# Rope's halves swapped by transfers, the gated heads' norm between attention items, and a transposed factor in the triangular inverse

## The chip, the cores and the metric

One core of one Trainium2 chip. The time is the device time of one execution in microseconds (us). TensorE (PE) multiplies into 8 PSUM banks, VectorE (DVE), ScalarE (ACT) and GpSimd (POOL) work elementwise, and SyncE (SP) issues the transfers.

## What is computed

Two transformer blocks in a row, on 256 tokens of width 1024, all in f32. The change touches four pieces of them.

```python
def _apply_rope(x, cos, sin):
    half = x.shape[-1] // 2
    x1, x2 = xf[..., :half], xf[..., half:]
    return jnp.concatenate([x1 * c - x2 * s, x2 * c + x1 * s], axis=-1)
...
    Tm = lax.linalg.triangular_solve(A + eye, jnp.broadcast_to(eye, A.shape),
                                     left_side=True, lower=True, unit_diagonal=True)
...
    o = _rmsnorm(o, norm_w) * jax.nn.silu(zf)
...
    s = jnp.einsum('bqhs,bqh->bqs', jax.nn.relu(s), wib)
    s = jnp.where(key_pos <= posb, s, -jnp.inf)
    _, idx = lax.top_k(s, topk)
```

The first block has two branches. One is a gated delta rule: 8 heads, chunks of 64 tokens, each chunk with the inverse of a unit lower triangular matrix, and the heads' output normed and gated (`_rmsnorm(o) * silu(z)`). The other is sparse attention: 8 index heads of width 64 score the keys, the best 64 of each query are kept, and 8 heads of width 128 with 2 key heads attend to them; queries and keys of both kinds go through rope. The branches are gated, added and followed by an MLP. The second block has a convolutional layer with a dense feed-forward part and a layer 1 with 12 heads of width 64, whose rope turns only 16 of the 64 dimensions, followed by experts.

## The kernel before

**Products.** Activations lie transposed: features on the 128 partitions, tokens along the columns (256, or 272 with 16 leading tokens, `T`). A weight is loaded by SP in blocks of 1 MB into a ring of 6 slots (`sp_blocks`), ACT copies the rounded high part of a block (`act_high`, line 410), and DVE subtracts it to have the low part (`dve_low`, line 425). POOL makes the low part of two blocks alone, the last two of the attention's queries (`pool_low`, line 431). PE runs three products per tile and 128 rows of depth (`mm3`, lines 435 to 437). An fp32 product that isn't split, as the rotations and the inverse's, is one instruction in the program and two records in the trace; a transpose is one record.

**Order.** Each engine's list is written by hand, and each engine works through its own list in order. Events order them among each other: `q.did(event)` raises one, `q.wait_ge(event)` holds the engine's whole list until it is there. The eight banks are taken in turn (`B.take`): whoever takes a bank waits until its last contents have been read (`B.drop`). SP's list is a loop over the weight blocks with other transfers put in at given block numbers (function `sp`).

**The inverse.** Twelve steps (`steps`: b = 16, 32, 64 by four groups of four matrices) keep a block triangular factor twice, as `D` and as its transpose `DT`. A step masks (POOL, line 1374), multiplies the masked matrix with `D` (`pe_inverse_a`, line 1344), copies the result to `Ys` (ACT, line 1390), and then multiplies for `DT` (line 1352) and, if b < 64, for `D` (line 1357); DVE subtracts both from what they were (lines 1398 and 1401). A group's next use of its `D` is four steps on.

**Rope.** For each tile PE multiplies by a matrix that swaps the halves and turns one sign (`pe_rope`, line 1586), into a bank; POOL multiplies the tile by the cosine in place (line 1591), DVE multiplies the bank by the sine into a temporary tile (line 1596) and adds (line 1602). There are 1 + 4 index tiles and 2 key tiles in the stage of the scan, 8 query tiles in the index stage (4 of them added by DVE between attention items, `dve_ropes_between`), and 6 key and 6 query tiles in layer 1.

**Index stage.** PE: values, index scores (line 1629), sums of the heads' squares (line 1544), then 8 query tiles of four blocks `aq` with the rotations and, inside the third block, 16 products that spread the norm's factors over the partitions (`pe_heads_norm`, line 1566). DVE: scores (line 1703), the best of each row (lines 1712 and 1714), the mask (lines 1718 and 1720), the heads' norms (`dve_heads`, line 1572, one for two heads), the ropes, and the low part of the normed heads (`dve_heads_split`, line 494; ACT makes the high part).

**Attention.** `pe_attention` and its fellows for ACT and DVE run 16 items (8 heads by two halves of the queries), each engine some items behind the one before it, and after each item they take one step of a second list, the filler: PE one of 16 gate tiles, DVE its copy out of the bank (line 1903), low parts of weights and four ropes, ACT casts. The output of two items shares a bank; DVE reads it last (line 1855, event `out`).

## Time and profile before

| | |
|---|---|
| median of 3 runs | 1814.17 us (1813.74 to 1815.82) |
| the profiled execution | 1815.71 us, of which the span 1814.0 |
| busy, share of the span | PE 1790.4 us (99%), DVE 1394.8 (77%), ACT 1075.1 (59%), POOL 122.6 (7%) |
| granted clock of TensorE, mean | 0.996 |
| chain of work that ended last | PE 90%, DVE 7%, ACT 2%, issue 1% |

All durations come from one profiled execution. "Busy" is time in instructions; TensorE's products are pipelined, so that neighbours overlap in the timeline, while the chain gives each only the time to the next. In brackets behind a timeline row stands the idle time before it and what ended that. The granted clock is a share of TensorE's full speed.

### The profile page before, as it was taken

To read this page: it belongs to the slowest core of one execution; us is meant where nothing else is said; L and a number is where in the kernel's file an instruction comes from. 1 tells how busy PE (TensorE), PEld (TensorE's weight loads), DVE (VectorE), ACT (ScalarE), POOL (GpSimd) and SP (SyncE) were. 2 spreads that over 40 slices of the span, in tenths; PEclk is the share of its full clock that TensorE was granted. 3 is DMA by queue.
4 is the path that set the end of the run, shared out by engine and by line. 5 is a ranking of instruction groups with operands and counts; after the bars stand their busy time and mean duration, and the time that the engine had idled before them with its cause. 6 is when DMAs were issued, how large, how long until landed. Compare 5 with 4: busy or idle time off the path is not lost.

```text
span 1814.0 us, 26895 instructions
## 1 busy us (share of the span) xinstructions
PE 1790.4 (99%) x11464; PEld 1611.7 (89%) x11464; DVE 1394.8 (77%) x1643; ACT 1075.1 (59%) x1198; POOL 122.6 (7%) x138
## 2 busy tenths in 40 slices
PE   9999999999999999999999999999999999999997
PEld 8999999999988999998998888888888888888885
DVE  6896487567674566655677899888889898889897
ACT  7753444556544444444336777767777776767674
POOL 1453150000000100000010000000000000000000
PEclk9999999999999999999999999999999999999999
DMA  9341333556555545565453599989998999899993
GB/s 287 116 129 48 94 117 117 181 183 217 186 187 198 186 151 185 185 231 168 152 173 118 202 379 373 369 315 374 352 376 309 377 349 378 308 379 349 378 368 134
DMA packets 260039, 438.91 MB, mean 242 GB/s; under 512 B 10341, under 2 KB 132792, under 8 KB 259784
## 3 DMA queue, kind: packets, MB, share of 16 engines
q1 hardware_dynamic: 259912, 437.11, 69.3%
q8 instruction: 92, 1.51, 0.3%
q14 instruction: 35, 0.29, 0.0%
HBM read 436.04 MB, written 1.05 MB: 241 GB/s over the span
## 4 chain that ended last, share of the span: by engine, by line
PE 90%; DVE 7%; ACT 2%; issue 1%; DMA 0%; SPq 0%; DVEq 0%; ACTq 0%
PE bank L437 26%; PE bank L435 26%; PE bank L436 26%; DVE ring_r L425 2%; PE bank L3208 1%; ACT hi_ring L410 1%; PE bank L3125 1%; PE bank L2488 1%; PE bank L1352 1%; PE bank L1344 1%; DVE arena L923 1%; PE bank L1811 1%; DVE arena L1714 0%; PE bank L1586 0%; DVE arena L1200 0%
## 5 line engine op out<-in xcount | busy, mean ns | idle before, releaser
L425 DVE TENSOR_TENSOR ring_r<-ring,hi_ring 128x2048 fp32r<-128x2048 f32 x402 | 906.9, 2282 | 248.3 <-ACT hi_ring L410 248.2
L410 ACT CAST hi_ring<-ring 128x2048 fp32r<-128x2048 f32 (+1 forms) x404 | 757.5, 1903 | 140.9 <-PE bank L437 140.6
L435 PE MATMUL bank<-hi_ring,arena_r 128*128 128x512 f32 (+1 forms) x1526 | 569.0, 373 | 0.7 <-DVE ring_r L425 0.7
L436 PE MATMUL bank<-ring_r,arena_r 128*128 128x512 f32 (+2 forms) x1534 | 567.4, 370 | 0.0
L437 PE MATMUL bank<-hi_ring,arena_r 128*128 128x512 f32 (+1 forms) x1526 | 566.4, 371 | 0.0
L435 PE MATMUL bank<-ring_r,hi_ring 128*128 128x256 f32 (+1 forms) x1400 | 400.1, 286 | 0.0
L437 PE MATMUL bank<-ring_r 128*128 128x256 f32 (+1 forms) x1400 | 395.4, 282 | 0.0
L436 PE MATMUL bank<-ring_r,hi_ring 128*128 128x256 f32 (+1 forms) x1400 | 395.3, 282 | 0.0
L435 PEld LDWEIGHTS bank<-hi_ring,arena_r 128*128 128x128 f32 x1526 | 286.8, 188 | 52.4 <-DVE ring_r L425 2.4
L436 PEld LDWEIGHTS bank<-ring_r,arena_r 128*128 128x128 f32 (+1 forms) x1534 | 287.9, 188 | 51.1
L437 PEld LDWEIGHTS bank<-hi_ring,arena_r 128*128 128x128 f32 x1526 | 286.9, 188 | 50.4
L435 PEld LDWEIGHTS bank<-ring_r,hi_ring 128*128 128x128 f32 x1400 | 264.6, 189 | 1.8 <-issue 1.0
L437 PEld LDWEIGHTS bank<-ring_r 128*128 128x128 f32 x1400 | 264.7, 189 | 0.0
L436 PEld LDWEIGHTS bank<-ring_r,hi_ring 128*128 128x128 f32 x1400 | 263.8, 188 | 0.2
L498 ACT CAST arena_r<-arena 128x256 fp32r<-128x256 f32 (+1 forms) x84 | 36.2, 434 | 80.1 <-DVE arena L2706 37.6
L498 ACT CAST arena_r<-bank 128x512 fp32r<-128x512 f32 (+1 forms) x62 | 32.3, 526 | 71.6 <-PE bank L3208 67.3
L3247 ACT ACTIVATE arena<-bank 128x512 f32<-128x512 f32 (+1 forms) x48 | 27.1, 564 | 64.6 <-PE bank L437 64.6
L494 DVE TENSOR_TENSOR arena_r<-arena,arena_r 128x256 fp32r<-128x256 f32 (+2 forms) x92 | 46.2, 507 | 3.2 <-ACT arena_r L498 2.2
L1653 ACT ACTIVATE arena<-bank 128x256 f32<-128x256 f32 (+1 forms) x27 | 10.4, 386 | 57.1 <-PE bank L437 57.1
L435 PE MATMUL bank<-arena_r,hi_ring 128*128 128x256 f32 x144 | 40.8, 283 | 0.0
L437 PE MATMUL bank<-arena_r,ring_r 128*128 128x256 f32 x144 | 40.7, 283 | 0.0
L436 PE MATMUL bank<-arena_r,hi_ring 128*128 128x256 f32 x144 | 40.4, 281 | 0.0
(422 smaller groups left out, 1641.8 us busy)
## 6 DMA issues: line engine op xcount, KB each, us to landing
ring<-in_w_gu_moe SPq DMA_DIRECT2D x176, 1024.0 KB, 6.3
ring<-in_w_down_moe SPq DMA_DIRECT2D x88, 1024.0 KB, 5.4
ring<-in_w_in SPq DMA_DIRECT2D x31, 1024.0 KB, 5.3
ring<-in_w_gu_dense SPq DMA_DIRECT2D x22, 1024.0 KB, 5.2
ring<-in_w_up SPq DMA_DIRECT2D x16, 1024.0 KB, 5.5
ring<-in_w_down SPq DMA_DIRECT2D x16, 1024.0 KB, 5.1
ring<-in_w_in_a SPq DMA_DIRECT2D x10, 1024.0 KB, 5.9
ring<-in_w_down_dense SPq DMA_DIRECT2D x10, 1024.0 KB, 5.1
```

Of the source, the lines that this page charges most:

```text
L410: q.e.copy(hi_ring[:, b:b + m], ring[:, a:a + m]).then_inc(*q.did(("hi", of.tag, i)))
L425: q.e.tensor_tensor(ring_r[:, a:a + m], ring[:, a:a + m], hi_ring[:, b:b + m].bitcast(F32), ALU.subtract).then_inc(*q.did(("lo", of.tag, i)))
L435: q.e.matmul(ps, a[0], b[0], start=first, stop=False)
L436: q.e.matmul(ps, a[0], b[1], start=False, stop=False)
L437: return q.e.matmul(ps, a[1], b[0], start=False, stop=last)
L494: q.e.tensor_tensor(lo, src, hi.bitcast(F32), ALU.subtract).then_inc(*q.did(*done))
L498: q.e.copy(hi, src).then_inc(*q.did(*done))
L923: q.e.scalar_tensor_tensor(out=d, in0=ps[:, 0:T - u], scalar=vcol("conv_w", 24 * (3 - u) + w0 + j), in1=d, op0=ALU.mult, op1=ALU.add).then ...
L1344: t = q.e.matmul(ps[:, x * P:(x + 1) * P], MTs[i % 3][:, x, :], D[:, m, :], start=True, stop=True)
L1352: t = q.e.matmul(ps[:, x * P:(x + 1) * P], Ys[i % 3][:, x, :], DT[:, m, :], start=True, stop=True)
L1811: t = q.e.matmul(ps[p0:p0 + hd, qt * P:(qt + 1) * P], u["v"](j), pt[:, j, :], start=(x == 0), stop=(x == len(use) - 1))
L3247: q.e.activation(hh[:, c0:c0 + n], R.banks(R.tag, "up", x, j, 0)[:, 0:n], ACT.Silu).then_inc(*q.did(("hsilu", R.tag, x, j)))
```

## The change

1. *Rope.* The rotation products and their matrices go. SP swaps the halves with transfers from SBUF to SBUF into a tile of its own (`swapped`): per tile four transfers for the index tiles, two for the keys and queries, and four per pair of tiles in layer 1; 20 + 4 + 16 + 24 in all. The sine table has the sign in it. POOL waits for the swapped tile in place of the bank; DVE multiplies the swapped tile by the sine in place, SBUF by SBUF, and adds. In layer 1 POOL sets the swapped tiles to zero beforehand.
2. *Inverse.* For b < 64 `D` isn't updated by products any more: PE transposes the new `DT`, two steps later in its list, and ACT copies it to `D`. DVE's second subtraction goes.
3. *Heads' norm.* Four parts, with the gate tiles 4, 7, 10 and 13 (`NORMED`): PE's four products behind the tile, DVE's norm behind its copy, ACT's high part one step and DVE's low part two steps later. The attention's output of two items waits for the normed heads whose place it takes, in place of all.
4. *Mask.* One instruction with a column of the constant, in place of two immediate operands.

```diff
     def pe_inverse_b(q, i):
...
-        if b < 64:
-            ps = B.take(q, "D", i)
-            for x, m in enumerate(g):
-                t = q.e.matmul(ps[:, x * P:(x + 1) * P], DT[:, m, :], Ys[i % 3][:, x, :], start=True, stop=True)
-            t.then_inc(*q.did(("ps", "D", i)))
+
+    def pe_inverse_turn(q, i):
+        b, g = steps[i]
+        q.wait_ge(("DT", i))
+        ps = B.take(q, "D", i)
+        for x, m in enumerate(g):
+            t = q.e.transpose(ps[:, x * P:(x + 1) * P], DT[:, m, :], ident)
+        t.then_inc(*q.did(("ps", "D", i)))
...
             if i:
                 pe_inverse_b(q, i - 1)
+            if i >= 2 and steps[i - 2][0] < 64:
+                pe_inverse_turn(q, i - 2)
...
+    def act_inverse_turn(q, i):
+        b, g = steps[i]
+        q.wait_ge(("ps", "D", i))
+        q.e.copy(fl(D, g), B("D", i)).then_inc(*q.did(("D", i)))
+        B.drop(("D", i), ("D", i))
...
-    def pe_rope(q, tile, d, rot, *events):
-        n = d.shape[-1]
-        ps = B.take(q, "rope", *tile)
+    def sp_swap(q, name, tiles, d, to, hd, half, *events):
+
         q.wait_ge(*events)
-        q.e.matmul(ps[:, 0:n], rot, d, start=True, stop=True).then_inc(*q.did(("ps", "rope", *tile)))
+        for p0 in range(0, P, hd):
+            low, high = slice(p0, p0 + half), slice(p0 + half, p0 + 2 * half)
+            q.e.dma_start(to[low], d[high]).then_inc(*q.landed(f"swap_{name}"))
+            q.e.dma_start(to[high], d[low]).then_inc(*q.landed(f"swap_{name}", *[("swapped", *tile) for tile in tiles]))
...
+    def dve_rope_sin(q, tile, sinn):
+        q.wait_ge(("swapped", *tile))
+        q.e.tensor_tensor(swapped[tile], swapped[tile], sinn, ALU.mult).then_inc(*q.did(("rsin", *tile)))
...
+    def sp_swap_index(q):
+
+        q.wait_ge(("ps", "S2", 1), ("ktm",))
+        for j in range(4):
+            sp_swap(q, f"iq{j}", [("iq", j)], iq[:, j, :], swapped["iq", j], 64, 32, ("raw", "iq", j))
+        sp_swap(q, "ik", [("ik",)], ik, swapped[("ik",)], 64, 32, ("raw", "ik", 0))
+
+    def sp_swap_keys(q):
+        for j in range(2):
+            sp_swap(q, f"ak{j}", [("ak", j)], ak[:, j, :], swapped["ak", j], 128, 64, ("raw", "ak", j))
...
-            q.e.tensor_scalar(mb[:, qt, :], work[:, qt, :], -2e38, NEG, ALU.is_gt, ALU.mult).then_inc(*q.did(("mb0", qt)))
+            q.e.scalar_tensor_tensor(out=mb[:, qt, :], in0=work[:, qt, :], scalar=-2e38, in1=neg1.to_broadcast([P, T]), op0=ALU.is_gt, op1=ALU.mult).then_inc(*q.did(("mb0", qt)))
...
-                q.wait_ge(("ohi", nm, o), ("yg", 3))
+                q.wait_ge(("ohi", nm, o), *([("yg", (o - 1) // 2)] if o else []))
...
     GATED = (("gate_a", gate_a), ("gate_b", gate_b))
+    NORMED = (4, 7, 10, 13)
 
     def pe_branch_gates(q):
+        n = 0
         for name, dst in GATED:
             for r in range(4):
-                yield from pe_tiles(q, name, r, name, nX, NM, SEQ, xn)
+                for j in pe_tiles(q, name, r, name, nX, NM, SEQ, xn):
+                    if n in NORMED:
+                        pe_heads_norm(q, NORMED.index(n))
+                    n += 1
+                    yield
...
+                    if n in NORMED:
+                        dve_heads(q, NORMED.index(n))
+                    if n - 2 in NORMED:
+                        dve_heads_split(q, NORMED.index(n - 2))
...
+            elif i == W.at["ik", 0] + NRAW - 1:
+                sp_swap_index(q)
+            elif i == W.at["ak", 0] + NRAW - 1:
+                sp_swap_keys(q)
+            elif i in range(W.at["aq", 0] + NRAW - 1, W.at["aq", 3] + NRAW):
+                sp_swap_queries(q, i - W.at["aq", 0] - NRAW + 1)
...
+            elif i in range(W.at["kx", 0] + NRAW - 1, W.at["kx", 2] + NRAW):
+                r = i - W.at["kx", 0] - NRAW + 1
+                sp_swap_two(q, "kx", kx, r, ("kx", 2 * r), ("kx", 2 * r + 1))
```

Three places in the engines' lists. The line numbers of the changed kernel are its own.

*The inverse, PE's list, steps 1 to 3.* Before: lines 1344, 1352 and 1357 are the three groups of four products of a step; 1246 belongs to the leading tokens' chunk.

```order
L1344 MATMUL bank<-arena 128x128 x4
L1246 MATMUL bank<-arena 128x128
L1352 MATMUL bank<-arena 128x128 x4
L1357 MATMUL bank<-arena 128x128 x4
L1344 MATMUL bank<-arena 128x128 x4
```

After: 1339 and 1347 are the first two groups, 1355 the four transposes, 1241 the leading tokens' chunk.

```order
L1339 MATMUL bank<-arena 128x128 x4
L1241 MATMUL bank<-arena 128x128
L1347 MATMUL bank<-arena 128x128 x4
L1355 MATMUL bank<-consts,arena 128x128 x4
L1339 MATMUL bank<-arena 128x128 x4
```

The third group has become transposes, of the factor that the step before last has made, behind the next step's second group.

*The gate tile 4, PE's list.* Before: the last three products of the tile, then an item's score product (1796), its transposes (1802) and its output products (1811).

```order
L435 MATMUL bank<-ring_r,hi_ring 128x256
L436 MATMUL bank<-ring_r,hi_ring 128x256
L437 MATMUL bank<-ring_r 128x256
L1796 MATMUL bank<-arena 128x272
L1802 MATMUL bank<-consts,arena 16x128
L1802 MATMUL bank<-consts,arena 128x128
L1811 MATMUL bank<-arena 128x128 x3
L435 MATMUL bank<-ring_r,hi_ring 128x256
```

After: the same, where 1793, 1799 and 1808 are the item's score product, transposes and output products, and 1562 the norm's.

```order
L427 MATMUL bank<-ring_r,hi_ring 128x256
L428 MATMUL bank<-ring_r,hi_ring 128x256
L429 MATMUL bank<-ring_r 128x256
L1562 MATMUL bank<-consts,sm 128x128 x4
L1793 MATMUL bank<-arena 128x272
L1799 MATMUL bank<-consts,arena 16x128
L1799 MATMUL bank<-consts,arena 128x128
L1808 MATMUL bank<-arena 128x128 x3
L427 MATMUL bank<-ring_r,hi_ring 128x256
```

Four products of the heads' norm, which take a bank, stand between the gate tile and the item.

*The way into the attention, DVE's list.* Before: the mask (1718, 1720), a low part of weights (425), the norms (1572), four ropes (1596, 1602), splits of normed heads (494), and the first item's sum with the mask (1864).

```order
L1718 TENSOR_SCALAR arena<-arena 128x272
L1720 TENSOR_TENSOR arena<-arena,consts 128x128
L425 TENSOR_TENSOR ring_r<-ring,hi_ring 128x2048
L1572 SCALAR_TENSOR_TENSOR arena<-arena,vec,bank 128x512 x4
L1596 TENSOR_TENSOR arena<-bank,consts 128x256 x3
L1602 TENSOR_TENSOR arena<-arena 128x256 x3
L1596 TENSOR_TENSOR arena<-bank,consts 128x256
L1602 TENSOR_TENSOR arena<-arena 128x256
L494 TENSOR_TENSOR arena_r<-arena,arena_r 128x512 x2
L425 TENSOR_TENSOR ring_r<-ring,hi_ring 128x2048
L494 TENSOR_TENSOR arena_r<-arena,arena_r 128x512 x2
L1864 TENSOR_TENSOR arena<-bank,arena 128x144
```

After: the mask is 1721 and 1723, the low part 417, the ropes 1593 and 1597, the first item's sum 1861.

```order
L1721 SCALAR_TENSOR_TENSOR arena<-arena,sm 128x272
L1723 TENSOR_TENSOR arena<-arena,consts 128x128
L417 TENSOR_TENSOR ring_r<-ring,hi_ring 128x2048
L1593 TENSOR_TENSOR arena<-arena,consts 128x256 x3
L1597 TENSOR_TENSOR arena<-arena 128x256 x3
L1593 TENSOR_TENSOR arena<-arena,consts 128x256
L1597 TENSOR_TENSOR arena<-arena 128x256
L417 TENSOR_TENSOR ring_r<-ring,hi_ring 128x2048
L1861 TENSOR_TENSOR arena<-bank,arena 128x144
```

Norms and splits are gone from here, and the sine products read tiles and constants in SBUF in place of banks.

## Rows read from the trace of the kernel before

**Rows 1.** The page, part 1: busy us (share of the span) and instructions of an engine.

```profile
PE 1790.4 (99%) x11464; PEld 1611.7 (89%) x11464; DVE 1394.8 (77%) x1643; ACT 1075.1 (59%) x1198; POOL 122.6 (7%) x138
```

**Rows 2.** Windows: us, busy us (instructions) by engine, granted clock, DMA share, GB/s.

```profile
147.00:177.00 30.00, 30.00 (x270) 30.00 (x269) 14.93 (x23) 8.31 (x16) 16.32 (x17) 1.00 0.12 37
242.00:278.00 36.00, 36.00 (x292) 35.27 (x291) 35.24 (x78) 14.84 (x22) 24.30 (x21) 1.00 0.44 129
```

**Rows 3.** Instructions of one line: duration in ns (min/median/max), first and last start.

```profile
L1586 PE MATMUL bank<-arena,consts x54: 377/379/483, 216.7 to 956.0; 128*128 128x256 f32 x48, 128*128 128x272 f32 x6
```

**Rows 4.** The chain, rotation products: start us, us, what.

```profile
216.83 2.18 PE bank L1586 x10
...
947.57 0.86 PE bank L1586 x4
...
955.28 0.64 PE bank L1586 x2
```

**Rows 5.** DMA issues: count, KB each, median us from issue to landing.

```profile
ring<-in_w_in SPq DMA_DIRECT2D x31, 1024.0 KB, 5.3
...
consts<-in_table SPq DMA_DIRECT2D x1, 1833.0 KB, 14.8
...
consts<-in_table SPq DMA_DIRECT2D x1, 128.0 KB, 2.3
```

**Rows 6.** Timeline of SP's queue: start us, us, what.

```profile
11.70 0.45 SPq L614 DMA_DIRECT2D sm<-in_a_log  x1
```

**Rows 7.** Timeline of DVE, the index stage.

```profile
224.12 0.78 DVE L1602 TENSOR_TENSOR arena<-arena 128x272 f32<-128x272 f32 x2
...
237.72 2.32 DVE L1703 SCALAR_TENSOR_TENSOR arena<-arena,sm 128x272 f32<-128x272 f32 x4 [2.76 <-ACT arena L1662]
```

**Rows 8.** The chain, the inverse's removed products and transposes of another stage.

```profile
150.43 0.89 PE bank L1357 x8
...
416.18 1.75 PE bank L2118 x16
```

**Rows 9.** Groups by line, the inverse's copies.

```profile
L1390 ACT COPY arena<-bank 128x512 f32<-128x512 f32 x12 | 7.0, 586 | 20.3 <-PE bank L1344 20.3
```

**Rows 10.** Windows with transposes, and the one of a lower clock.

```profile
416.00:419.00 3.00, 3.00 (x29) 3.00 (x28) 3.00 (x4) 0.55 (x3) 0.00 (x0) 1.00 0.69 236
232.00:240.00 8.00, 8.00 (x42) 6.67 (x42) 3.73 (x9) 3.98 (x9) 0.00 (x0) 0.57 0.19 66
```

**Rows 11.** Timeline of PE, the last query block and the first item.

```profile
259.50 0.28 PE L435 MATMUL bank<-ring_r,hi_ring 128*128 128x256 f32 x1
...
268.63 0.41 PE L1796 MATMUL bank<-arena 128*128 128x144 f32 x2
```

**Rows 12.** Timeline of POOL, the same stretch.

```profile
252.91 4.52 POOL L431 TENSOR_TENSOR ring_r<-ring,hi_ring 128x2048 fp32r<-128x2048 f32 x1
```

**Rows 13.** Timeline of DVE, ahead of the attention.

```profile
254.81 2.79 DVE L1718 TENSOR_SCALAR arena<-arena 128x272 f32<-128x272 f32 x1
...
257.84 0.29 DVE L1718 TENSOR_SCALAR arena<-arena 128x272 f32<-128x272 f32 x1
...
260.58 2.71 DVE L1572 SCALAR_TENSOR_TENSOR arena<-arena,vec,bank 128x512 f32<-128x512 f32 x4
...
264.21 2.27 DVE L1602 TENSOR_TENSOR arena<-arena 128x256 f32<-128x256 f32 x3
```

**Rows 14.** Timeline of DVE, two attention steps.

```profile
304.98 0.42 DVE L1903 COPY arena<-bank 128x256 f32<-128x256 f32 x1 [2.18 <-PE bank L437]
...
309.15 0.42 DVE L1903 COPY arena<-bank 128x256 f32<-128x256 f32 x1 [0.20 <-PE bank L437]
```

**Rows 15.** Waits of PE: us in all, times, longest.

```profile
PE bank L1796 <- DVE arena L1596: 1.6, 1, 1.6
...
PE bank L1811 <- ACT arena L1839: 0.8, 2, 0.7
```

More of the change, by code:

```diff
@@ L47, in shape_constants @@
         out[f"m{b}"] = ((s // (2 * b) == c // (2 * b)) & (c % (2 * b) >= b) & (s % (2 * b) < b)).astype(f)
-    for name, hd, half in (("R128", 128, 64), ("R64", 64, 32), ("R16", 64, 8)):
-        r = np.zeros((P, P), f)
-        for m in range(P):
-            if m % hd < half:
-                r[m + half, m] = -1
-            elif m % hd < 2 * half:
-                r[m - half, m] = 1
-        out[name] = r
     out["hmask"] = (s // 16 == np.arange(8)[None, :]).astype(f)
@@ L547, in emit @@
     mb, m8, work = at(15664, 2, T), at(16208, 2, 8), at(16224, 2, T)
-    rope_tmp = [at(14080 + T * j, T) for j in range(3)]
+    swapped = {("ik",): at(15168, T)}
+    swapped |= {("iq", j): at(14080 + T * j, SEQ) for j in range(4)}
+    swapped |= {("ak", j): at(13056 + T * j, T) for j in range(2)}
+    swapped |= {("aq", j): at(SEQ * j, SEQ) for j in range(8)}
     rel = [at(17584 + T * j, T) for j in range(3)]
@@ L579, in emit @@
     qx = at(14368, 6, SEQ)
-    rope_q = [at(15904 + SEQ * j, SEQ) for j in range(3)]
-    rope_k = [at(13856 + SEQ * j, SEQ) for j in range(3)]
+    swap2 = {"kx": at(22376, 6, SEQ), "qx": at(23912, 6, SEQ)}
+    swapped |= {(name, j): swap2[name][:, j, :] for name in swap2 for j in range(6)}
     gg = pair_at(6656, 22, SEQ)
@@ L1448, in pe_scan @@
                 pe_linear(q, name, r, name, nX, x0, n, xn)
-                if c and hp:
-                    for tile, d in IQ:
-                        pe_rope(q, tile, d, cc("R64"), ("raw", tile[0], tile[1] if len(tile) > 1 else 0))
                 q.wait_ge(("vn", c, hp))
@@ L1463, in pe_scan @@
                 t.then_inc(*q.did(("ps", "oT", c, hp)))
-        for tile, d in AK:
-            pe_rope(q, tile, d, cc("R128"), ("raw", *tile))
         q.mark("scan")
@@ L1558, in dve_heads_inverse, with pe_heads_norm @@
         q.e.reciprocal(rh, rh).then_inc(*q.did(("rh",)))
-    def pe_heads_norm(q):
+    def pe_heads_norm(q, r):
         q.wait_ge(("rh",))
-        for r in range(4):
-            ps = B.take(q, "hn", r)
-            for x in range(4):
-                t = q.e.matmul(ps[:, x * P:(x + 1) * P], rh[:, 4 * r + x:4 * r + x + 1].to_broadcast([P, P]), ident, start=True, stop=True)
-            t.then_inc(*q.did(("ps", "hn", r)))
+        ps = B.take(q, "hn", r)
+        for x in range(4):
+            t = q.e.matmul(ps[:, x * P:(x + 1) * P], rh[:, 4 * r + x:4 * r + x + 1].to_broadcast([P, P]), ident, start=True, stop=True)
+        t.then_inc(*q.did(("ps", "hn", r)))
     def dve_heads(q, r):
@@ L1606, in dve_ropes @@
+    def dve_ropes(q, items):
         for a in range(0, len(items), 3):
-            part = items[a:a + 3]
-            for c, (tile, d, sinn) in enumerate(part):
-                dve_rope_sin(q, tile, d, sinn, tmps, c, [("roped", *items[a - 3 + c][0])] if a else [])
-            for c, (tile, d, sinn) in enumerate(part):
-                dve_rope_add(q, tile, d, tmps, c)
+            for tile, d, sinn in items[a:a + 3]:
+                dve_rope_sin(q, tile, sinn)
+            for tile, d, sinn in items[a:a + 3]:
+                dve_rope_add(q, tile, d)
@@ new lines, in sp_swap_index, with sp_swap_queries @@
+    def sp_swap_index(q):
[6 more added lines that the diff above has]
+            sp_swap(q, f"ak{j}", [("ak", j)], ak[:, j, :], swapped["ak", j], 128, 64, ("raw", "ak", j))
+    def sp_swap_queries(q, r):
+        q.wait_ge(("end", "scan", "pe"))
+        for j in (2 * r, 2 * r + 1):
+            sp_swap(q, f"aq{j}", [("aq", j)], aq[:, j, :], swapped["aq", j], 128, 64, ("raw", "aq", j))
@@ L1641, in pe_index_in @@
         for r in range(4):
[L1642 to L1647 removed]
+            pe_linear(q, "aq", r, "aq", nX, NM, SEQ, xn)
         q.mark("index")
@@ L1910, in act_branch_gates @@
                 act_high(q, W.at[name, r] + 2)
-                yield
-                yield
+                for _ in range(2):
+                    if n - 1 in NORMED:
+                        act_heads_split(q, NORMED.index(n - 1))
+                    n += 1
+                    yield
     def act_sigmoids(q):
@@ L2752, in pe_layer1 @@
         advance(pairs, 2)
-        for tile, d in ROPE_Q[4:6]:
-            pe_rope(q, tile, d, cc("R16"), ("raw", *tile))
         items = len(moba.items)
@@ L2887, in token_low, with dve_rope_two @@
         dve_split(q, xt[c].hi[:, part], xt[c].lo[:, part], xv[:, c, part], ("xthi", c, hf), ("xt", c, hf))
-    def dve_rope_two(q, items, tmps, r):
+    def dve_rope_two(q, items, r):
         q.wait_ge(("sin2",))
-        for c in range(2):
-            tile, d = items[2 * r + c]
-            dve_rope_sin(q, tile, d, sin2, tmps, c, [("roped", *items[2 * r - 2 + c][0])] if r else [])
-        for c in range(2):
-            dve_rope_add(q, *items[2 * r + c], tmps, c)
+        for tile, d in items[2 * r:2 * r + 2]:
+            dve_rope_sin(q, tile, sin2)
+        for tile, d in items[2 * r:2 * r + 2]:
+            dve_rope_add(q, tile, d)
     def dve_layer1(q):
```

86 lines of the change are left out of this document (32 added, 54 removed).

## The prediction

> **What bounds the kernel now.** I read the page first: PE is busy 1790.4 us, 99% of the span, and DVE 77% [rows 1]. A microsecond taken off PE is one off the span wherever PE itself comes last, so each part is read in its own stretch. Then the windows [rows 2]: in the inverse (147 to 177) PE is busy 30.00 of 30.00 us and DVE 14.93, so PE alone decides; in the last part of the index stage (242 to 278) PE is full again, but DVE is busy 35.24 of 36.00, so there are two candidates. The timelines of the single engines and the waits of PE come last, for the places where the two meet. The profiled run took 1815.71 us for its span of 1814.0 and lies 1.54 above the median of 1814.17: I work against the run and take off 1.54 at the end. About 0.2% (3.6 us) can be told from no change.
>
> **Rotation products.** Line 1586 has 54 records, two to each of 27 products [rows 3]. In the chain of waits five of them take 2.18 us (0.436 each), a pair of layer 1 takes 0.86, the last pair 0.64 [rows 4]. Off PE: index 7 x 0.436 = 3.05; queries 8 x 0.43 = 3.44; layer 1 5 x 0.86 + 0.64 = 4.94. Sum **-11.43**. All of it stands between products that PE runs without a pause.
>
> **What the swaps cost.** 64 transfers join SP's queue. The trace has no transfer from SBUF to SBUF; the nearest rows are loads: 128 KB in 2.3 us, a 1 MB block in 5.3, and 1833 KB in 14.8 [rows 5]. A swap moves 16 to 70 KB, so I take 2.3 alone, and 5.3 if it lands behind a weight block. An issue takes SP 0.45 [rows 6]. They would show in two places. *Keys:* the second key tile's product ends at 216.83 [rows 4], its copy about 0.4 later, its two issues at 218.1, and with a landing L the swap is there at 218.1 + L. Two sines and two sums, 0.39 each, end DVE's ropes 1.57 later, against 224.90 now; DVE's last scores stood idle for 2.76 us, waiting on PE's side [rows 7], and PE is 3.05 earlier there. So L up to 224.90 + 2.76 - 3.05 - 1.57 - 218.1 = 4.9 costs nothing. *Layer 1:* the last query product ends at 947.57 [rows 4], 3.44 earlier with four pairs gone; copy and four issues end by 946.4, and the pair is wanted where its rotation ended, at 955.92 less 4.3: 5.2 us of room. Cost taken: 0, because the 128 KB row is nearest in size; bounds 0 and 0.4 (5.3 for the keys). Below 0 is excluded, nothing waits for less. The weight loads behind them: the next load waits for the slot of the very block whose tiles the swaps wait for, so it is put off by a copy and four issues, 2.2 us, and the block it brings is used five blocks later: 0. POOL's two memsets stand ahead of layer 1's key products, where POOL has nothing queued; without that cover the first pair's cosine would wait for them, a few us.
>
> **The turned factor.** In the inverse four products of line 1357 take 0.89 us, and that goes in 8 steps. In its place stand four transposes each: 16 transposes of another stage took 1.75 in the chain [rows 8], so four take 0.44. 8 x (0.89 - 0.44) = **-3.6**. Were a transpose as dear as a product, 0; a loss would need a wait. The copy moves to ACT (0.59 each like line 1390's [rows 9], ACT is busy 8.31 of 30 us), DVE loses 8 subtractions. The next use of D comes four steps on, over 8 us, of which subtraction, turn, copy and one more product take about half: hidden.
> The granted clock is 1.00, the level of 2.4 GHz, in the window with the 16 transposes [rows 10]. The Trainium skill, "TensorE: Matmul & The Clock Gate", section "Part 4: PE-mode transpose", has a rule against this term: a transpose does not count as busy time for the clock as a product does. That is a rival below; the trace so far speaks against it.
>
> **The heads' norm.** Its 16 products take 3.57 us (0.22 each by the four of 0.89), ahead of the last query block now, between attention items then: still paid, 0 by themselves. Two things follow. (1) PE began the last query block at 259.50 [rows 11], and its low part, made by POOL, ended at 252.91 + 4.52 = 257.43 [rows 12]: 2.07 of room. Without the 3.57 ahead of it PE waits 1.50: **+1.5** (bounds 0, if POOL gains on PE, and 3.57). (2) Each of four attention steps takes one more of the eight banks. By the turn, the output two items on gets the bank whose reader is DVE's output instruction (line 1855), which then comes late, behind a norm of 0.68 (2.71 for four [rows 13]) and, two steps on, a split. DVE idles 2.18 us in even steps and 0.20 in odd ones [rows 14], so what is added to an odd step delays all behind it. I put each of the four at 0.75, a norm and a little of a split: **+3.0**; bounds 0 (DVE in time) and 4 x (2 x 0.68 - 0.20) = 4.6.
>
> **The attention's start.** PE now waits 1.6 us for a sine to give back a rope bank and 0.7 for ACT [rows 15]. No rope bank is left, and DVE is rid of norms and splits just before: **-2.3** (bounds 0 and -2.3). Will DVE be ready for the first item? PE would come to it at 268.63 [rows 11] - 3.05 - 3.57 - 3.44 + 1.5 = 260.1. DVE ended the low part ahead of the norms at 260.58 [rows 13], 3.05 earlier 257.5; three sines and a sum of about 0.5 end at 259.5. A narrow yes. The mask's first product took 2.79, its second 0.29 [rows 13], and the first ended at 257.60, just behind POOL's 257.43; the new form saves DVE 0 to 2.5 and PE, which isn't waiting, nothing.
> Beside POOL, DVE's sums of two SBUF tiles took 2.27 for three [rows 13], against 0.78 for two when POOL was done [rows 7]: slowed, not stopped. The Trainium skill, "SBUF — State Buffer", section "Who interferes with whom", has it harder: a DVE instruction with two SBUF inputs and a GpSimd one that reads SBUF shut each other out for the whole instruction. By that rule the three sines, now with both inputs in SBUF, and the sum each wait for a POOL instruction, 0.76 + 0.39 by the sums' rows, to 262.1: the estimate would be 2.0 worse.
>
> **Sum**: -11.43 - 3.6 - 2.3 + 1.5 + 3.0 = -12.8; 1815.71 - 12.8 = 1802.9 for the profiled run, **1801.3** against the median.
>
> **Rivals.**
> *DVE and POOL take over the index stage and the attention* (0.22). For it: DVE's 35.24 of 36 us, a margin of 0.6 us at the first item, sines that read SBUF while POOL's cosines run. Against: the norms' 2.71 and as much again of splits leave DVE's list there. Then only the inverse and layer 1 stay: -3.6 - 4.94 = -8.5; 1805.6.
> *No new wait* (0.14): POOL's low part comes early enough and the banks in time; 1.5 + 3.0 fall away: -17.3; 1796.8. For it: DVE's idle 2.18 every second step.
> *The clock* (0.04): with 32 transposes TensorE falls once to its lower level, 1.2 GHz. It fell between 232 and 240, where the granted clock is 0.57 on average [rows 10], after a stretch of scores and one-column sums: 8 x 0.43 = 3.4 lost. -9.4; 1804.7.
> *The transposes save nothing* (0.04): the change does not do there what it says; -9.2; 1804.9.
> *Slower* (0.04): one mechanism, late swaps. SP sends them in the queue of the weight blocks; if one lands not after 2.3 but, as the 1833 KB load, after 14.8, the keys hold DVE's list with all scores behind them for 14.8 - 4.9 = 9.9 us, and layer 1's last pair comes 14.8 - 5.2 = 9.6 late. +19.5 - 12.8 = +6.7; 1820.9. The sign turns at a landing of 11.5. Against: the load of 128 KB took 2.3.
> The forecast itself has 0.50; 0.02 is left for what I don't see.
>
> **Numbers.** The likeliest is 1801.3. The range takes in the case without new waits, the forecast with the bounds of its unknown terms, the clock, the dear transposes and the DVE case up to 1.4 above its price: 1796.0 to 1807.0. Faster by over 0.2% (below 1810.5) are the forecast and the four rivals on its side, 0.94, less 0.03 for DVE waits so much longer that they eat the rest: 0.91; within 0.2%: those and the unseen, 0.05; slower: 0.04.
>
> **What would show it.** Inverse: groups of four transposes of 0.44, the stage 3.6 shorter, clock 1.00. Swaps landing in 2 to 5 us, and no DVE wait on them. Layer 1: no gap on PE until its pairs. Index: PE waiting about 1.5 for POOL's low part before the last query block. Attention: four waits of PE for DVE's output, below 1.2 us each. Wrong: over 5 us of PE waiting on DVE or POOL between 205 and 290, landings over 10 us, transposes of 0.89, a lower clock between 147 and 177.

## The result, and the profile after

| | before | after |
|---|---|---|
| median | 1814.61 us (1813.74 to 1817.99, 18 runs) | 1810.89 (1808.88 to 1813.62, 18 runs) |
| the profiled execution | 1815.71, span 1814.0 | 1809.86, span 1808.1 |
| granted clock, mean | 0.996 | 0.994 |

The ratio is 0.9978 with a 95% interval of 0.9971 to 0.9984: 3.7 us faster, where 12.8 were forecast; the median lies above the range's 1807.0. The two profiled executions are 5.85 apart, and that is the difference which the traces can be asked about. The page's busy times, as [rows 1]:

```profile
PE 1779.5 (98%) x11378; PEld 1601.8 (89%) x11378; DVE 1392.6 (77%) x1635; ACT 1079.8 (60%) x1206; POOL 132.3 (7%) x141
```

PE has 10.9 us less work, but the span is only 5.9 shorter, so some five became idle time of PE. Where, a comparison of places shows: for the same instruction, how much earlier it stands than before.

| place | before | after | ahead | gain of the stretch | forecast |
|---|---|---|---|---|---|
| inverse, first group of products | 147.70 | 148.68 | -0.98 | -0.98 | 0 |
| inverse, end | 176.83 | 174.15 | 2.68 | +3.66 | +3.6 |
| first index score | 224.67 | 218.92 | 5.75 | +3.07 | +3.05 |
| first query product | 238.09 | 234.15 | 3.94 | -1.81 | 0 |
| first attention item | 268.63 | 261.97 | 6.66 | +2.72 | +5.51 |
| last output product of the attention | 336.9 | 335.7 | 1.2 | -5.46 | -4.27 |
| layer 1, first pair's score | 957.9 | 951.9 | 6.0 | +4.8 | +4.94 |
| end | 1814.0 | 1808.1 | 5.9 | -0.1 | 0 |

The forecast column is the prediction's sum laid out by place: 5.51 is 3.44 + 3.57 - 1.5, and -4.27 is the norm's 3.57 paid here, its 3.0 of waits and the 2.3 that was to go. Three places brought what was promised. The losses are in four: ahead of the inverse, at the index scores, at the attention's first item, and inside the attention.

**The inverse.** The chain of waits of the kernel after, as [rows 8]:

```profile
152.52 0.89 PE bank L1347 x8
153.42 0.44 PE bank L1355 x4
153.85 0.89 PE bank L1339 x8
```

Line 1355 holds the transposes: four in 0.44, where four products took 0.89. The clock, in windows:

```profile
142.00:148.00 6.00, 6.00 (x38) 5.82 (x39) 6.00 (x7) 1.55 (x3) 0.00 (x0) 0.72 0.01 3
148.00:174.00 26.00, 26.00 (x236) 26.00 (x234) 8.49 (x14) 12.95 (x24) 16.12 (x17) 1.00 0.13 42
228.00:236.00 8.00, 8.00 (x41) 6.67 (x41) 4.31 (x11) 4.50 (x11) 0.00 (x0) 0.57 0.00 0
262.00:268.00 6.00, 6.00 (x36) 5.92 (x37) 5.86 (x12) 1.46 (x3) 0.89 (x1) 0.72 0.56 176
```

The granted clock is 1.00, the level of 2.4 GHz, over all transposes. It fell in the three other windows, towards the level of 1.2 GHz: 142 to 148, ahead of the inverse, in code that the change does not touch (6 x 0.28 = 1.7 us lost; the inverse begins 0.98 later than before); 228 to 236, as before [rows 10]; and 262 to 268, just behind the wait of PE at the first item (1.7 lost).

**The swaps.** DMA issues with the median time to landing, and one issue in SP's timeline:

```profile
arena<-arena SPq DMA_DIRECT2D x16, 64.0 KB, 2.0
arena<-arena SPq DMA_DIRECT2D x16, 32.0 KB, 1.9
...
arena<-arena SPq DMA_DIRECT2D x4, 68.0 KB, 4.8
arena<-arena SPq DMA_DIRECT2D x4, 34.0 KB, 1.9
```
```profile
199.30 0.59 SPq L1583 DMA_DIRECT2D arena<-arena  x1
```

The last column is a median. Index and query tiles land in 1.9 to 2.0 us; of the keys' four transfers two landed 5.2 us behind their issue, one 3.2 and the last, of the second tile, 4.3, at 219.50. The prediction counts the landing from 218.1; the inverse has brought this place forward by 2.68, so that is 215.4 here, and the landing was 4.1 under a bound of 4.9. An issue took 0.59, not 0.45.

**The index scores.** DVE's timeline of the ropes (1593 sines, 1597 sums), POOL's beside it, and ACT's:

```profile
212.82 2.23 DVE L1593 TENSOR_TENSOR arena<-arena,consts 128x272 f32<-128x272 f32 x3
214.97 2.72 DVE L1597 TENSOR_TENSOR arena<-arena 128x272 f32<-128x272 f32 x3
...
220.80 0.78 DVE L1597 TENSOR_TENSOR arena<-arena 128x272 f32<-128x272 f32 x2
```
```profile
212.87 4.53 POOL L1589 TENSOR_TENSOR arena<-arena,consts 128x272 f32<-128x272 f32 x5 [40.57 <-DMA arena<-arena]
```
```profile
221.62 1.34 ACT L1523 ACTIVATE arena<-arena 128x256 f32<-128x256 f32 x4 [3.20 <-DVE arena L1597]
```

Six instructions of DVE take 4.95 us beside POOL's cosines and 0.39 each (0.78 for two) without them; singly, the five slow ones of the six end 0.28 to 0.30 us behind the end of a cosine. The list of ropes takes 8.8 us, from 212.8 to 221.58. Its last sines began at 219.53, when DVE's list was free (219.60) and the second key tile had just landed (219.50): either would have held them there. ACT's squares stand behind its last sum, idle for 3.20, and ACT's first work on an index score behind those squares, while PE had come to the first score at 218.92.

**The attention's start.** DVE and POOL, as [rows 13] and [rows 12]; then the waits of PE between 195 and 345, as [rows 15]:

```profile
250.85 2.97 DVE L1721 SCALAR_TENSOR_TENSOR arena<-arena,sm 128x272 f32<-128x272 f32 x1
253.85 0.71 DVE L1723 TENSOR_TENSOR arena<-arena,consts 128x128 f32<-128x128 f32 x1
254.48 0.97 DVE L1721 SCALAR_TENSOR_TENSOR arena<-arena,sm 128x272 f32<-128x272 f32 x1
255.49 0.71 DVE L1723 TENSOR_TENSOR arena<-arena,consts 128x128 f32<-128x128 f32 x1
256.12 2.82 DVE L417 TENSOR_TENSOR ring_r<-ring,hi_ring 128x2048 fp32r<-128x2048 f32 x1
258.86 2.67 DVE L1593 TENSOR_TENSOR arena<-arena,consts 128x256 f32<-128x256 f32 x3
261.46 1.08 DVE L1597 TENSOR_TENSOR arena<-arena 128x256 f32<-128x256 f32 x3
```
```profile
248.94 4.57 POOL L423 TENSOR_TENSOR ring_r<-ring,hi_ring 128x2048 fp32r<-128x2048 f32 x1
253.48 7.78 POOL L1589 TENSOR_TENSOR arena<-arena,consts 128x256 f32<-128x256 f32 x7
```
```profile
PE bank L1793 <- issue: 2.5, 1, 2.5
PE bank L1808 <- DVE arena_r L1852: 1.8, 4, 0.6
PE bank L427 <- POOL ring_r L423: 1.6, 1, 1.6
PE bank L427 <- DVE arena_r L1852: 0.4, 1, 0.4
```

The mask's first instruction (1721) begins while POOL makes a low part (423) and ends at 253.82, 0.3 behind POOL's end. The rest of the list then runs beside POOL's cosines, and the three sines take 2.67. In the kernel before those cosines waited for a rotation's bank and came behind the mask and the low part:

```profile
263.02 3.18 POOL L1591 TENSOR_TENSOR arena<-arena,consts 128x256 f32<-128x256 f32 x4 [5.59 <-PE bank L1586]
```

PE waits 2.46 at the first item (line 1793). The profile names nobody for this wait ("issue"), but the item begins 0.10 us behind the end of DVE's first sum (1597), here and in each of the six other kernels below that show the wait. The wait for POOL's low part is 1.56, where 1.50 was forecast; the five for DVE's output, 1.8 + 0.4 = 2.2, where four in all of 3.0 were.

So the theory after the result: **POOL stops DVE**. A DVE instruction with two inputs in SBUF gets nowhere while POOL works, which costs PE's wait at the item and the delay at the index scores; the outputs' order in DVE's list costs 2.2 more. Rivals: the mask's new form is what waits; DVE's list in the index stage is simply too long; at the index scores the keys' late landing is what delays; the gated heads between the items cost the difference; the inverse or layer 1 brought less than they seem to.

### The profile page after: what moved, and what is told of

The parts are those of the page before. It is cut to its first block, busy times and chain, and to the rows that moved or that the text cites. A ratio compares the mean times of both kernels' runs of the same rounds, so it can differ in the third digit from the quotient of the medians.

```text
span 1808.1 us, 26768 instructions
## 1 busy us (share of the span) xinstructions
PE 1779.5 (98%) x11378; PEld 1601.8 (89%) x11378; DVE 1392.6 (77%) x1635; ACT 1079.8 (60%) x1206; POOL 132.3 (7%) x141
## 4 chain that ended last, share of the span: by engine, by line
PE 89%; DVE 6%; ACT 2%; issue 2%; POOL 1%; DMA 0%; SPq 0%; DVEq 0%; POOLq 0%; ACTq 0%
PE bank L427 27%; PE bank L429 27%; PE bank L428 27%; DVE ring_r L417 2%; PE bank L3215 1%; ACT hi_ring L402 1%; PE bank L3132 1%; PE bank L2500 1%; PE bank L1347 1%; PE bank L1339 1%; DVE arena L918 1%; DVE arena L1195 0%; PE bank L3339 0%; PE bank L2130 0%; PE bank L3340 0%
```

## Experiments

Each time is a median, with the ratio to the kernel before run on the same chip (whose medians were 1815.5 to 1815.9; it had 1814.61 beside the change, so that a difference of 1 us to the change's median tells nothing).

### The inverse alone, layer 1 alone, and both

The factor alone, in the kernel before (point 2 of the change):

```diff
-            q.wait_ge(("mt", i), ("D", before(i)), ("DT", before(i)))
+            q.wait_ge(("mt", i), ("D", before(i)))
...
+            t = q.e.transpose(ps[:, x * P:(x + 1) * P], DT[:, m, :], ident)
```

> The kernel before with the turned factor alone. My theory (the removed product time is real in its own stretch, and what was lost was lost around the index stage and the attention): the inverse is 3.66 us shorter, as in the changed kernel, and nothing after it changes, so about 3.7 us faster than before (ratio 0.9980). Rival (transposes let TensorE's clock fall): a lower granted clock between 140 and 180 and a gain of 0 to 2 us.

1811.98 us, 0.9978 (0.9969 to 0.9987): 3.9 us. Layer 1's swaps alone:

```diff
-            dve_rope_two(q, ROPE_K, rope_k, r)
+            dve_rope_two(q, ROPE_K, r)
...
+            elif i in range(W.at["kx", 0] + NRAW - 1, W.at["kx", 2] + NRAW):
+                r = i - W.at["kx", 0] - NRAW + 1
+                sp_swap_two(q, "kx", kx, r, ("kx", 2 * r), ("kx", 2 * r + 1))
```

> The kernel before with the swaps in layer 1 alone, 24 of the 64 transfers and 12 of the 27 products. My theory: 4.8 us faster than before (0.9974), as the distance between the last product of the first block and the first pair product shrank by 4.8 in the changed kernel. Rival (the swaps or POOL's two memsets push waits into layer 1's pairs): 3 us or less.

1809.77, 0.9970 (0.9959 to 0.9981): 6.1 us. Both diffs together:

> The kernel before with the turned factor and the layer 1 swaps, with index stage and attention as they were. Theory A (these two are worth what they were priced at and add): 3.7 + 4.8 = 8.5, up to 9.3 by the two measured alone, ratio 0.9949 to 0.9953, granted clock 0.996 as before; then the rest of the change, index swaps and moved norm, costs 5 us rather than giving 4.3. Theory B (a shorter kernel meets a lower clock whatever is cut out): 6 us or less at a clock of 0.994.

1806.11, 0.9954 (0.9941 to 0.9968): 9.5 us, more than the whole change brings. These two parts are worth their terms or more. In the profiles of these three kernels the fall of the clock at the index scores lost 1.7 us, in that of the kernel before 3.4, so some of the 6.1 and the 9.5 can be the clock's. The other parts, in the index stage and the attention, then cost about 5 us where they were to gain 4.3 (3.05 + 3.44 + 2.3 - 1.5 - 3.0).

### Index, key and query swaps alone

In the kernel before, with the new mask but with the heads' norm in its old place and neither inverse nor layer 1 changed. Layer 1's rotation matrix lies there where another table is written over it, so layer 1's queries and keys are turned by other numbers, in the same instructions.

```diff
-                if j == 6:
-                    pe_ropes_aq(q, range(4))
-        pe_ropes_aq(q, range(4, 8))
...
+            elif i in range(W.at["aq", 0] + NRAW - 1, W.at["aq", 3] + NRAW):
+                sp_swap_queries(q, i - W.at["aq", 0] - NRAW + 1)
```

> The kernel before with the swaps of index, key and query tiles (40 transfers, 15 products less) and the new mask form, norm and inverse and layer 1 as before. By the products alone it would be 6.5 us faster, and 2.3 more for the attention's start. Theory A (DVE and POOL set the way into the attention, so that removed product time turns into PE's waits, and the clock falls behind the wait): PE's wait ahead of the first item is near 4, as with the norm back in the changed kernel (4.1), the clock is 0.994, and the time is from 1 us faster to 3 us slower than before. Theory B (only the moved norm cost): 6 us or more faster.

1818.10, 1.0016 (1.0007 to 1.0025): 2.5 us slower, though PE has 15 rotation products, 6.5 us, less to do. Its DVE and its POOL:

```profile
255.82 6.42 DVE L1742 SCALAR_TENSOR_TENSOR arena<-arena,sm 128x272 f32<-128x272 f32 x1
```
```profile
253.89 4.56 POOL L430 TENSOR_TENSOR ring_r<-ring,hi_ring 128x2048 fp32r<-128x2048 f32 x1
258.40 3.54 POOL L1588 TENSOR_TENSOR arena<-arena,consts 128x256 f32<-128x256 f32 x5
```

One mask instruction lasts through the low part and five cosines (POOL's end is 261.94, the mask's 262.24), and PE waits 4.8 us for the first item. The clock falls ahead of the inverse (1.7 us lost) and around the end of that wait (3.4). The loss needs neither the moved norm nor the changed inverse.

### The heads' norm back in the index stage

```diff
-    NORMED = (4, 7, 10, 13)
+    NORMED = ()
...
+                if j == 4:
+                    for n in range(4):
+                        pe_heads_norm(q, n)
```

> The changed kernel with the heads' norm back in the index stage. Theory A (the move only shifts the same work, its bank waits of 2.2 us and the wait for POOL of 1.56 are paid back by what leaves DVE's list ahead of the attention): within 2 us of the changed kernel; PE's wait ahead of the first item grows from 2.46 to about 3.0, and its start is later by 2.6. Theory B (the moved norm is what ate the gain): 4 us or more faster than the changed kernel, near 1806.

1809.76, 0.9965 (0.9951 to 0.9978), about the time of the change. The waits for DVE's output are gone and so is the one for POOL, but the mask takes 6.40 and PE's wait at the first item grows to 4.1:

```profile
253.71 6.40 DVE L1727 SCALAR_TENSOR_TENSOR arena<-arena,sm 128x272 f32<-128x272 f32 x1
```

So the norm's move is not what lost the gain; it exchanges one wait for another. (The profiled execution, 1813.14, is the slowest of its five.)

### The mask's old form

```diff
-            q.e.scalar_tensor_tensor(out=mb[:, qt, :], in0=work[:, qt, :], scalar=-2e38, in1=neg1.to_broadcast([P, T]), op0=ALU.is_gt, op1=ALU.mult).then_inc(*q.did(("mb0", qt)))
+            q.e.tensor_scalar(mb[:, qt, :], work[:, qt, :], -2e38, NEG, ALU.is_gt, ALU.mult).then_inc(*q.did(("mb0", qt)))
```

> The changed kernel with the mask's old form. Theory A (whatever its form, the mask waits out POOL's instructions beside it): DVE's two masks and two sums take 4 to 5.4 us as now (5.35), and the time is within 0.7 us of the changed kernel. Theory B (the new form, with two inputs in SBUF, is what made DVE late for the first item): the four take 3.65 as before, PE's wait of 2.46 falls to about 0.8, 1.7 us faster than the changed kernel.

1811.19, 0.9974 (0.9964 to 0.9985), the time of the change. The old form waits as well:

```profile
251.16 2.85 DVE L1721 TENSOR_SCALAR arena<-arena 128x272 f32<-128x272 f32 x1
```

PE's wait at the first item was 1.7, and the one for ACT 2.2 in place of 0.2. The rival on the mask's form falls. The old form has one tensor as input, so the theory's "two inputs" is too narrow; on the other hand the searches for the best of each row (1715, 1717) kept their 0.43 us beside POOL's low part and products. Which instructions are held is known here only for those shown.

### POOL's list turned round

POOL's eight products on the gated heads go ahead of its first low part, in time that it spent idle (11.98 us) waiting for ACT. The low parts and the cosines then come earlier, and DVE and POOL meet elsewhere.

```diff
-        pool_low(q, POOL_LOW[0])
         pool_heads(q)
+        pool_low(q, POOL_LOW[0])
```

> The changed kernel with POOL's eight gate products of the heads moved ahead of its first low part, into 12 us in which POOL is idle. Theory A (POOL's list is what the last query block and DVE wait for): the wait of 1.56 for the low part vanishes, the mask and the sines run beside an idle POOL, PE's wait of 2.46 ahead of the first item falls below 0.5, and the fall of the clock behind it goes too: 3.5 to 5.5 us faster than the changed kernel. Theory B (the products now run beside DVE's index scores and slow them by as much): within 1 us of it.

1806.66, 0.9953 (0.9940 to 0.9967): 4.2 below the change's median. DVE's mask:

```profile
253.45 0.43 DVE L1721 SCALAR_TENSOR_TENSOR arena<-arena,sm 128x272 f32<-128x272 f32 x1
253.92 0.29 DVE L1723 TENSOR_TENSOR arena<-arena,consts 128x128 f32<-128x128 f32 x1
254.13 0.43 DVE L1721 SCALAR_TENSOR_TENSOR arena<-arena,sm 128x272 f32<-128x272 f32 x1
254.60 0.29 DVE L1723 TENSOR_TENSOR arena<-arena,consts 128x128 f32<-128x128 f32 x1
```

POOL's cosines ended at 253.37 here, and the same instruction takes 0.43 in place of 2.97. PE's waits at the first item (2.46) and for POOL's low part (1.56) are both gone, so not all of the 4.2 comes from DVE. The profiled execution took 1813.52, 6.9 above the median: the clock fell in layer 1, from 954.5 to 968.2, which lost 6.8. In exchange POOL's products now meet DVE's index scores, of which seven take 5.00 us in place of 3.70, so the meeting is moved, to where it costs less. The same edit where the norm is in the index stage, so that no wait for the output is in play:

> The changed kernel with the heads' norm back in the index stage and POOL's gate products early. With the norm back alone, the mask instruction took 6.40 us (253.71 to 260.11), to the end of POOL's low part and of five cosines, and PE waited 4.1 for the first item. Theory A (that shutting out, not the length of DVE's list, is what the swaps lose): the mask takes 0.43, PE's wait for the first item falls below 1.5, and the time is 3 to 5 us under that of the norm back alone, 1805 to 1807. Theory B (DVE's list with the norms is too long anyway): the wait stays above 3 and the gain is below 1.5 us.

1805.78, 0.9948 (0.9935 to 0.9962), against 1809.76 for the norm there without the edit; the runs of the two (1803.68 to 1807.01, 1808.14 to 1813.14) do not overlap. The mask's 6.40 are 0.43, the wait of 4.1 is gone:

```profile
249.65 0.43 DVE L1727 SCALAR_TENSOR_TENSOR arena<-arena,sm 128x272 f32<-128x272 f32 x1
```

One swap of two calls in POOL's list, with DVE's and PE's instructions as they were, gives 4 us in both kernels, and in the second no wait for POOL's low part was there to go: POOL stops DVE, and PE pays for it.

### The output ahead of the gate's copy

DVE reads an attention output in the step before, between its low part and the gate tile's copy, in place of behind the norm and the split.

```diff
-            if 0 <= i - 5 < N and H.get(i - 5)[1]:
...
                 next(filler, None)
+                if 0 <= i - 4 < N and H.get(i - 4)[1]:
...
+                next(filler, None)
```

> The changed kernel with DVE's last reading of an attention output put ahead of the copy of the gate tile, half a step earlier. Theory A (with the norm's bank the turn of eight banks meets the output that DVE reads last, which costs 0.4 to 0.6 us at each of four steps): PE's waits for line 1852 of 2.2 us in all vanish, 2 us faster than the changed kernel. Theory B (DVE is simply late in these steps by the norm and the split): the waits stay over 1.5 us, no gain.

1805.84, 0.9954 (0.9941 to 0.9968), 5.0 below the change. The waits of PE for line 1852 (2.2) are gone. In its profile the wait at the first item was 0.4 as well, ACT's and POOL's waits 2.0 longer, and the clock lost 5.1 us in place of 6.8; how much of the 5.0 the edit alone brings is not settled by it.

### DVE's list made shorter ahead of the scores

A low part is moved from the head of DVE's index scores to their middle.

```diff
+                dve_low(q, W.at["av", 0] + 2)
...
     def dve_index_in(q):
-        dve_low(q, W.at["av", 0] + 2)
```

> The changed kernel with one low part of weights (2.28 us) moved on DVE from ahead of the index scores into the idle time ahead of the last four. Theory A (PE's index scores wait for banks that ACT and DVE give back late): the twelve scores around 223 to 226 are done about 1.4 us sooner and all behind them too, 1.4 us faster. Theory B (the best of each row and POOL's low part set the attention's start anyway): no gain, PE's waits ahead of the attention grow by 1.4.

1810.58, 0.9976 (0.9967 to 0.9985), no gain. ACT waits for the end of DVE's ropes, ahead of that low part, and PE's waits stayed at 2.5, 1.7 and 1.6. What holds the scores is the ropes, not what stands behind them. With POOL's and the output's edits added:

> The three edits together. If each is worth what theory A says and they add, 7 to 9 us faster than the changed kernel, 1802 to 1804. If they share one path (the start of the attention), 5 us.

1804.27, 0.9935 (0.9922 to 0.9949). Without the low part's edit, those two alone:

> The changed kernel with POOL's gate products early and the attention's output read early, without the moved low part. If that third edit was worth nothing, the time is that of the three together within 1 us, 1803 to 1805; if it gave its 1.4 us there, 1.4 slower than the three.

1802.42, 0.9927 (0.9914 to 0.9941): the low part's edit adds nothing to them either.

### The index tiles in another order

On top of those two, the index tile that comes from the keys is turned fourth, not first, in the lists of swaps, cosines and sines.

```diff
         for j in range(4):
+            if j == 3:
+                pool_rope(q, ("ik",), ik, cc("cosI"))
             pool_rope(q, ("iq", j), iq[:, j, :], cc("cosI", NM))
```

> The last kernel with the index swaps, cosines and sines in the order iq0, iq1, iq2, ik, iq3 in place of ik first, so that POOL's cosines run while the tiles arrive and not beside DVE's sines. Theory A (in the index stage ACT, and behind it PE's scores, wait for the end of DVE's list of ropes, which POOL's cosines slow): DVE's ropes take 6 us in place of 8.7, PE's scores end 1.5 us sooner, 1.5 us faster than without. Theory B (the scores wait for something else): no gain.

1801.03, 0.9924 (0.9910 to 0.9938), the fastest kernel here, 9.9 below the change; its interval overlaps with that of the kernel without the new order, 1.4 us above it. DVE's ropes in it:

```profile
213.20 1.62 DVE L1594 TENSOR_TENSOR arena<-arena,consts 128x256 f32<-128x256 f32 x3
214.75 1.08 DVE L1598 TENSOR_TENSOR arena<-arena 128x256 f32<-128x256 f32 x3
```

The first six take 2.70 in place of 4.95, because POOL's cosines are not beside all of them. ACT's squares begin at 220.55, with 1.83 idle in place of 3.20, and PE comes from the first score to the first query product in 13.56 us, against 15.23 in the change and 13.42 before. DVE now waits twice for the keys' swaps (0.67 and 0.46), and the second key tile landed sooner too, 3.3 us behind its issue, so the run does not part DVE's list from the landing. In the kernel of all three edits the tile landed 0.2 behind the first score, in place of 0.6, and the ropes still ended 2.8 behind it: there DVE's list was the later of the two. Of PE's waits between 195 and 345 one line is left:

```profile
PE bank L1810 <- ACT arena L1838: 1.6, 2, 1.4
```

### A longer table

The fall of the clock ahead of the inverse stood in the change but not in the kernel before, and the change's table is 384 columns shorter. Zero columns make it as long as it was.

```diff
+    for name in ("R128", "R64", "R16"):
+        out[name] = np.zeros((P, P), f)
```

> The changed kernel with 384 columns of zeros in the table of constants, so that the load at the start is as long as before the change; nothing reads them. Of ten kernels so far with the short table five profiles show the clock fall between 142 and 148, of four with the long one none. Theory A (the opening's new timing lets the pause at 140 meet a fall): no fall there, and the median clock of its runs is 0.995, about 1 us faster than the changed kernel. Theory B (chance, or the pauses further on): clock 0.994 and the time of the changed kernel within 0.7 us.

1810.66, 0.9975 (0.9964 to 0.9986), the time of the change. Its profile has no fall there, but the mask took 7.15:

```profile
250.22 7.15 DVE L1723 SCALAR_TENSOR_TENSOR arena<-arena,sm 128x272 f32<-128x272 f32 x1
```
```profile
248.33 4.60 POOL L425 TENSOR_TENSOR ring_r<-ring,hi_ring 128x2048 fp32r<-128x2048 f32 x1
252.85 4.23 POOL L1591 TENSOR_TENSOR arena<-arena,consts 128x256 f32<-128x256 f32 x6
```

With the instructions of the change, the mask here came in only behind POOL's cosines (they end at 257.08, the mask at 257.37), there ahead of them. Which of the two happens is not settled. Of the eleven profiles with a table shorter than before's five show the fall ahead of the inverse, of the five with the long one (the kernel before among them) none: too few to tell, and what makes it stays open.

## Why the prediction missed

**What held.** The rotation products were worth their sizes where PE was free to use it: 3.07 against 3.05 in the scan's stage, 4.8 against 4.94 in layer 1. The turned factor gave 3.66 against 3.6, with the clock at 1.00; the rival by which transposes bring the clock down did not come, and the one by which they are as dear as products neither. The swaps of the index and query tiles landed in 1.9 to 2.0 where 2.3 was taken; the keys' came close to their bound, as told below. The attention's -2.3 held too: of its waits for a rope bank and for ACT 0.2 is left. POOL's low part held PE for 1.56 against 1.50, the bank waits for 2.2 against 3.0.

**The step that failed** is "Will DVE be ready for the first item? ... A narrow yes", and in it "slowed, not stopped". I had read three sums in 2.27 us [rows 13] as DVE going on slowly beside POOL, added up three sines and a sum at about 0.5 us each, and found 0.6 us of margin. The traces show an instruction of 0.43 us lasting 2.97, 6.42 or 7.15, each time until 0.3 us behind the end of a POOL instruction, and 0.43 when POOL is idle. The row that said so was on the table: the mask's first product took 2.79 and its second 0.29, and the first ended just behind POOL's low part [rows 12, 13]. I priced it as something that the new form may save, instead of as the rule for all that follows. I also left POOL's cosines where they were, though nothing held them behind a rotation any more. From the mask's start to the end of the low part DVE took 8.0 us, where it had taken 5.8 and I had put the same; the sines and the first sum took 3.0 where I had put 2.0. So the wait of PE at the first item, which the sum had at nothing, was 2.46, and behind it a lower clock took 1.7 more.

The Trainium skill, "SBUF — State Buffer", section "Who interferes with whom", has it that a DVE instruction with two SBUF inputs and a GpSimd instruction that reads SBUF exclude each other for the whole instruction; the traces agree (0.43 alone; 2.97, 6.40 and 7.15 beside POOL). By that rule I had an estimate of 2.0 worse, and the wait measured 2.46. That they lie so close is luck: the estimate put 4.6 on the sines and the sum, which took 3.0, and nothing on the mask and the low part, which took 2.2 more.

**A step with too narrow a bound** is the keys' one: "So L up to ... 4.9 costs nothing". In the changed kernel's time its sum with the measured landing of 4.1 has the ropes end at 221.1 (215.4 + 4.1 + 1.57), and they ended at 221.58; with the 2.3 that it expected it has 219.3. But it took DVE's idle 2.76 at the last scores [rows 7] as room, and the first to wait is ACT: its squares follow DVE's last sum, and its work on the scores follows the squares. Before, that sum ended 0.2 us behind PE's first score (224.90, 224.67), now 2.7 behind. That cost 1.81 us, of which the kernel with the new order has 1.67 back. Both DVE's slow list and the late landing put the last sines where they are; that POOL alone is the cause here, as at the first item, is not shown.

**What was not in the sum:** the clock's fall ahead of the inverse (0.98) and the one behind the wait at the first item (1.7). The rival on the clock had priced a fall at 3.4 but put it at the transposes. The one behind the wait makes most of the attention's loss of 1.19, and the waits for DVE's output were 0.8 shorter than forecast.

Together: 12.8, less 2.79 at the queries, 1.81 at the scores, 1.19 in the attention and 0.98 ahead of the inverse, with 0.1 lost after layer 1 and the small differences of the three good terms, is the 5.9 between the profiles. The rival nearest to the outcome is "DVE and POOL take over the index stage and the attention": the mechanism is its own, but it stopped at the gain being lost (1805.6), while the index part alone ran 2.5 us slower than before.

**Still open:** the cause of the fall ahead of the inverse, what the keys' landing and what DVE's slow list cost at the index scores, how much the output's move alone is worth, and what lets DVE in between two POOL instructions or not. That PE's waits bring the lower clock at the attention's start is argued from where it falls, not shown by itself: between 240 and 290 the seven kernels that have the new ropes and POOL's old list each show one or two falls, and each of these begins within 1.6 us of the end of a PE wait of over 1 us: at the first item in four, for POOL's low part or for ACT in the others; yet waits as long stand without a fall (1.6 in the kernel before). The five with POOL's list turned round, where the waits at the item and for the low part are gone, have none there. But four of these five, and no other profile, have one in layer 1 (between 947 and 968; 1.7 us lost in three and 6.8 in one), so a fall that is gone in one place may come in another.

## What to carry to other kernels

When a matmul is replaced by VectorE work on SBUF operands, lay VectorE's list beside GpSimd's in time, at the time that GpSimd's will have after the change, and count every two-input instruction (here `tensor_scalar` as well) that meets one of GpSimd's as ending with it, not as running slower. Before the new work is blamed, reorder GpSimd's list into its own idle time: two calls exchanged were worth 4 us here, as much as the inverse's whole new form. Room on an engine is measured at whoever waits first for its last instruction, not at its own idle time.

## What the runs showed of the hardware

- One DVE instruction can be held through several POOL instructions in a row: 6.42 us through a low part and five cosines, 7.15 through a low part and six. `tensor_scalar` (2.85) and `scalar_tensor_tensor` (2.97) are held alike; `max8` and `match_replace8` kept 0.43 beside POOL.
- POOL's cosines lengthen too: 0.70 each away from DVE's list (2.82 for four), 1.11 beside DVE's list (7.78 for seven), and 2.71 for one beside a low part of DVE (with the norm back in the index stage, 261.21 to 263.92; the low part ended at 263.32).
- Swaps inside SBUF of 32 to 64 KB land in 1.9 to 2.0 us (medians), those of 68 KB among weight loads in 3.2 to 5.2, and SP needs 0.59 to issue one.
- A fall of the clock lost 1.7, 3.4, 5.1 or 6.8 us at a time, and kernels with the same code up to that place differ in whether they show it (142 to 148 us).
